# Interleaving the K, indexer, V and Q projection chains of a decoder layer with generators

## The diff under test

The parts become Python generators that stop at each point where they would wait for another engine. `interleave` runs one step of each in turn and so sets the program order. Each generator has its own temporaries and PSUM banks (`mkctx`). In the first stage, two key heads, the indexer key, the V tiles and the next group's four tiles go round together. In the query stage, units run three at a time; a barrier stands between the rotary tables and the first weight load, and the temporaries take over the tables' scratch.

```diff
+    def g_rope_combine(self, out_bf, x_ap, Tx, xb_bf, Txb, ropeP, Cc, Sn, Ttab, Tout, n):
+        pa, Tpa = self.pbank()
+        self.mm(pa[:, 0:n], ropeP, xb_bf, True, True, [Txb, self.Tconst], [Tpa])
+        yield
...
+    def g_rms_T(self, raws, Traws, ones, invn, n):
...
+            self.act(sq[:, 0:n], raw, AF.Square, [Tr], [Tsq])
+            self.mm(pa[:, 0:n], ones, sq[:, 0:n], i == 0, i == len(raws) - 1, [Tsq, self.Tconst], [Tpa])
+        yield
...
+    def interleave(self, items):
+        active = list(items)
+        while active:
+            for it in list(active):
+                gen, ctx = it
+                self._load(ctx)
+                try:
+                    next(gen)
+                except StopIteration:
+                    active.remove(it)
+                self._save(ctx)
...
-                self.tmpf = [(self.f32(512), T(f"tf{i}")) for i in range(6)]
-                self.tmpb = [(self.bf(512), T(f"tb{i}")) for i in range(4)]
+                ctxs = [self.mkctx(3, 2, 0, [1]), self.mkctx(3, 2, 2, [3]), self.mkctx(5, 3, 4, [5])]
+                ctxV = self.mkctx(0, 0, None, [6, 7])
...
-                    parts = (lambda: a_khead(g, 0), lambda: a_khead(g, 1), lambda: a_ik(g), lambda: a_v(g))
-                    for pi_, part in enumerate(parts):
-                        if g + 1 < NG:
-                            a_hT(g + 1, pi_)
-                        part()
+                    items = [(g_khead(g, 0, ctxs[0]), ctxs[0]), (g_khead(g, 1, ctxs[1]), ctxs[1]), (g_ik(g, ctxs[2]), ctxs[2]),
+                             (g_v(g), ctxV)]
+                    if g + 1 < NG:
+                        items.append((g_hT(g + 1), ctxV))
+                    self.interleave(items)
...
+                S.barrier()
+                self.top = b1e_top
+                qctx = [self.mkctx(3, 2, 0, [1]), self.mkctx(3, 2, 2, [3]), self.mkctx(3, 2, 4, [5])]
...
+                def run_batches(mk):
+                    for b0 in range(0, len(mk), 3):
+                        batch = mk[b0:b0 + 3]
+                        self.interleave([(f(qctx[j]), qctx[j]) for j, f in enumerate(batch)])
+
                 for ch in range(2):
                     w, Tw = self.wload(w_in, O_IQ + ch * 512, 512)
...
+                    run_batches([(lambda ctx, pp=pp, half=half, w=w, Tw=Tw, ch=ch: g_iq(w, Tw, pp, ch * 4 + pp, half, ctx))
+                                 for pp in range(4) for half in range(2)])
```

More of the change, by code:

```diff
@@ L357, in rms_T, with mkctx, _load, _save @@
         return sd[:, 0:n], Tsd
+    def g_rope_combine(self, out_bf, x_ap, Tx, xb_bf, Txb, ropeP, Cc, Sn, Ttab, Tout, n):
+        pa, Tpa = self.pbank()
+        self.mm(pa[:, 0:n], ropeP, xb_bf, True, True, [Txb, self.Tconst], [Tpa])
+        yield
+        t1, T1 = self.tmpf[self.tidx % len(self.tmpf)]
+        self.tidx += 1
+        t2, T2 = self.tmpf[self.tidx % len(self.tmpf)]
+        self.tidx += 1
+        self.tt(t1[:, 0:n], x_ap, Cc, ALU.mult, [Tx, Ttab], [T1])
+        self.tt(t2[:, 0:n], pa[:, 0:n], Sn, ALU.mult, [Tpa, Ttab], [T2])
+        self.tt(out_bf, t1[:, 0:n], t2[:, 0:n], ALU.add, [T1, T2], [Tout], eng='gpsimd')
+    def g_rms_T(self, raws, Traws, ones, invn, n):
+        pa, Tpa = self.pbank()
+        for i, (raw, Tr) in enumerate(zip(raws, Traws)):
+            sq, Tsq = self.tmpb[self.bidx % len(self.tmpb)]
+            self.bidx += 1
+            self.act(sq[:, 0:n], raw, AF.Square, [Tr], [Tsq])
+            self.mm(pa[:, 0:n], ones, sq[:, 0:n], i == 0, i == len(raws) - 1, [Tsq, self.Tconst], [Tpa])
+        yield
+        sd, Tsd = self.tmpf[self.tidx % len(self.tmpf)]
+        self.tidx += 1
+        self.act(sd[:, 0:n], pa[:, 0:n], AF.Ln, [Tpa, self.Tconst], [Tsd], bias=self.cols[:, C_EPS:C_EPS + 1], scale=invn)
+        self.act(sd[:, 0:n], sd[:, 0:n], AF.Exp, [Tsd], [Tsd], scale=-0.5)
+        return sd[:, 0:n], Tsd
+    def mkctx(self, nf, nb_, raw_bank, aux_banks):
+        return dict(tmpf=[(self.f32(512), T("cf")) for _ in range(nf)], tmpb=[(self.bf(512), T("cb")) for _ in range(nb_)],
+                    ppool=list(aux_banks), raw=raw_bank, pidx=0, tidx=0, bidx=0)
+    def _load(self, ctx):
+        self.tmpf, self.tmpb, self.ppool = ctx['tmpf'], ctx['tmpb'], ctx['ppool']
+        self.pidx, self.tidx, self.bidx = ctx['pidx'], ctx['tidx'], ctx['bidx']
+    def _save(self, ctx):
+        ctx['pidx'], ctx['tidx'], ctx['bidx'] = self.pidx, self.tidx, self.bidx
+    def interleave(self, items):
[9 more added lines that the diff above has]
+                self._save(ctx)
+    def BK(self, b):
+        return self.psum[:, b, :], self.pT[b]
     def build(self):
@@ L459, in a_hT, with g_khead @@
                     self.make_hT(xall[ti * 128:(ti + 1) * 128, :], gbc, Tg, hTg[:, :, tt_ * 128:(tt_ + 1) * 128], ThTg, ti)
-                def a_khead(g, kvh):
+                def g_khead(g, kvh, ctx):
                     hTg, ThTg = hbufs[g % 2]
@@ L464, in a_khead @@
                     gs = slice(g * 512, (g + 1) * 512)
-                    raw, Traw = self.pbank()
+                    raw, Traw = self.BK(ctx['raw'])
                     self.projT(wkv, Twkv, kvh * 128, 128, hTg, ThTg, raw, Traw)
-                    rstd, Trs = self.rms_T([raw], [Traw], ones, 1.0 / 128, 512)
+                    yield
+                    rstd, Trs = yield from self.g_rms_T([raw], [Traw], ones, 1.0 / 128, 512)
                     kn, Tkn = self.tmpb[self.bidx % len(self.tmpb)]
@@ L470, in a_khead, with g_ik @@
                     self.stt(kn, raw, cols[:, C_GK:C_GK + 1], rstd, ALU.mult, ALU.mult, [Traw, Trs, Tconst], [Tkn])
-                    self.rope_combine(kT[:, kvh, gs], kn, Tkn, kn, Tkn, ropePk, Ct[:, 0, :], St[:, 0, :], Ttb, TkT, 512)
-                def a_ik(g):
+                    yield from self.g_rope_combine(kT[:, kvh, gs], kn, Tkn, kn, Tkn, ropePk, Ct[:, 0, :], St[:, 0, :], Ttb, TkT, 512)
+                def g_ik(g, ctx):
                     hTg, ThTg = hbufs[g % 2]
@@ L476, in a_ik @@
                     gs = slice(g * 512, (g + 1) * 512)
-                    raw, Traw = self.pbank()
+                    raw, Traw = self.BK(ctx['raw'])
                     self.projT(wkv, Twkv, 512, 128, hTg, ThTg, raw, Traw)
[L479 to L482, removed]
+                    yield
+                    ikb, Tikb = self.tmpb[0]
+                    ikf, Tikf = self.tmpf[0]
                     self.copy(ikb, raw, [Traw], [Tikb], eng='scalar')
@@ L486, in a_ik @@
                     self.mm(pm, blk64, ikb, True, True, [Tikb, Tconst], [Tpm])
-                    cen, Tcen = self.tmpf[self.tidx % len(self.tmpf)]
-                    self.tidx += 1
+                    yield
+                    cen, Tcen = self.tmpf[1]
                     self.tt(cen, ikf, pm, ALU.subtract, [Tikf, Tpm], [Tcen])
-                    sq, Tsq = self.tmpb[self.bidx % len(self.tmpb)]
-                    self.bidx += 1
+                    sq, Tsq = self.tmpb[1]
                     self.act(sq, cen, AF.Square, [Tcen], [Tsq])
@@ L494, in a_ik @@
                     self.mm(pv, blk64, sq, True, True, [Tsq, Tconst], [Tpv])
-                    sd, Tsd = self.tmpf[self.tidx % len(self.tmpf)]
-                    self.tidx += 1
+                    yield
+                    sd, Tsd = self.tmpf[2]
                     self.act(sd, pv, AF.Ln, [Tpv, Tconst], [Tsd], bias=cols[:, C_EPS:C_EPS + 1], scale=1.0)
@@ L499, in a_ik, with g_v @@
                     self.tt(cen, cen, sd, ALU.mult, [Tcen, Tsd], [Tcen])
-                    ikn, Tikn = self.tmpb[self.bidx % len(self.tmpb)]
-                    self.bidx += 1
+                    ikn, Tikn = self.tmpb[2]
                     self.ts(ikn, cen, cols[:, C_IKG:C_IKG + 1], cols[:, C_IKB:C_IKB + 1], ALU.mult, ALU.add, [Tcen, Tconst], [Tikn])
-                    self.rope_combine(ikT[:, gs], ikn, Tikn, ikn, Tikn, ropePi, Ct[:, 1, :], St[:, 1, :], Ttb, Tik, 512)
-                def a_v(g):
+                    self.tidx = 3
+                    yield from self.g_rope_combine(ikT[:, gs], ikn, Tikn, ikn, Tikn, ropePi, Ct[:, 1, :], St[:, 1, :], Ttb, Tik, 512)
+                def g_v(g):
                     hTg, ThTg = hbufs[g % 2]
@@ L512, in a_v, with g_hT @@
                         self.copy(Vt[:, ti, :], pvb[:, 0:256], [Tpvb], [TV], eng='scalar')
+                        yield
+                def g_hT(g):
+                    for tt_ in range(4):
+                        a_hT(g, tt_)
+                        yield
                 a_trig(0)
+                self._load(ctxV)
                 for tt_ in range(4):
                     a_hT(0, tt_)
+                self._save(ctxV)
                 for g in range(NG):
@@ L519, in build @@
                         a_trig(g + 1)
-                    parts = (lambda: a_khead(g, 0), lambda: a_khead(g, 1), lambda: a_ik(g), lambda: a_v(g))
-                    for pi_, part in enumerate(parts):
-                        if g + 1 < NG:
```

(33 more changed lines are left out.)

## What the kernel has to compute

```python
def dsa_branch(b_q, b_k, b_v, b_z, i_q, i_k, i_w, positions, ...):
    q = partial_rope(rms_norm(b_q.reshape(bsz, s, B_HEADS, B_HEAD_DIM), q_norm_gain), positions)
    k = partial_rope(rms_norm(b_k.reshape(bsz, s, B_KV_HEADS, B_HEAD_DIM), k_norm_gain), positions)
    v = b_v.reshape(bsz, s, B_KV_HEADS, B_HEAD_DIM)
    iq = partial_rope(i_q.reshape(bsz, s, IDX_HEADS, IDX_DIM), positions)
    ik = partial_rope(layer_norm(i_k, idx_k_ln_gain, idx_k_ln_bias)[:, :, None, :], positions)[:, :, 0]
    ...
    # per block of 128 queries: index scores, top 256 keys, softmax attention over them
```

## The kernel as it stood

| what | value |
|---|---|
| time, median of 2 runs | 3705.51 us |
| the profiled execution's own time | 3728.53 us |
| its span on the slowest core (core 2) | 3727.0 us |
| TensorE / VectorE / ScalarE / GpSimd busy | 66% / 32% / 28% / 7% of the span |
| chain that ended last | TensorE 60%, VectorE 13%, DMA 13%, ScalarE 9%, issue 5% |
| 300 to 400 us (first stage) | TensorE 39.47, VectorE 34.82, ScalarE 38.89 us busy, granted clock 0.66 |
| 1000 to 1100 us (query heads) | TensorE 54.02, VectorE 16.41, ScalarE 14.68 us busy, granted clock 0.64 |
| 1300 to 1500 us (index scores) | TensorE 183.23, VectorE 127.94, ScalarE 103.01 us busy, granted clock 0.56 |

### Profiler output for the unedited kernel

How to read it: one execution, slowest core, us unless ns; L and a number is a source line. 1 busy time by engine, 2 the same in 40 slices (tenths; PEclk the granted TensorE clock), 3 DMA queues, 4 the chain that set the end, 5 groups by cost and what they waited for, 6 DMA issues and landing times.

```text
span 3727.0 us, 29310 instructions; the slowest of 8 cores (3665.7 to 3727.0 us)
## 1 busy us (share of the span) xinstructions
PE 2444.0 (66%) x9480; PEld 939.9 (25%) x9480; DVE 1198.1 (32%) x1530; ACT 1048.0 (28%) x1608; POOL 275.8 (7%) x220
## 2 busy tenths in 40 slices
PE   0443344426557898899989417578586787696878
PEld 0222222212112121221212102233232333242333
DVE  3333333242114657547373570014013010010111
ACT  2334333330114455555555203122022100010000
POOL 0000000002110000000000000100122021211110
PEclk9766666758765665665655758789797898898989
DMA  5111111131110000000000001570522424335257
GB/s 115 53 55 48 48 52 55 33 98 23 23 23 1 1 1 1 1 0 1 1 1 1 0 0 23 92 109 15 91 46 45 68 34 68 49 53 95 41 99 172
DMA packets 113477, 161.68 MB, mean 43 GB/s; under 512 B 9264, under 2 KB 97584, under 8 KB 107568
## 3 DMA queue, kind: packets, MB, share of 16 engines
q0 software_dynamic: 95184, 90.90, 16.6%
q1 hardware_dynamic: 11664, 54.75, 4.7%
q10 hardware_dynamic: 6480, 14.16, 1.1%
HBM read 242.31 MB, written 8.39 MB: 67 GB/s over the span
## 4 chain that ended last, share of the span: by engine, by line
PE 60%; DVE 13%; DMA 13%; ACT 9%; issue 5%; DVEq 0%; POOL 0%; ACTq 0%; POOLq 0%; SPq 0%
PE psum L251 57%; DMA arena<-w_in 7%; ACT arena L225 6%; DVE arena L238 4%; DVE arena L234 3%; PE psum L255 2%; ACT L225 2%; DVE arena L246 2%; DVE arena L228 2%; DMA arena<-w_out 1%; DMA arena<-w_a 1%; DVE arena L235 1%; DVE arena L243 1%; ACT arena L242 1%; DVE arena L232 1%
## 5 line engine op out<-in xcount | busy, mean ns | idle before, releaser
L251 PE MATMUL psum<-arena 128*128 128x512 bf16 (+4 forms) x8664 | 2354.6, 419 | 729.7 <-DMA arena<-w_in 358.2
L251 PEld LDWEIGHTS psum<-arena 128*128 128x128 bf16 (+1 forms) x8664 | 858.1, 103 | 2211.5 <-issue 1586.4
L225 ACT ACTIVATE arena<-psum 128x512 bf16<-128x512 f32 (+2 forms) x1112 | 657.9, 596 | 1725.2 <-PE psum L251 1723.8
L255 PE MATMUL psum<-arena 128*128 128x128 bf16 x816 | 97.2, 309 | 549.8 <-DVE arena L238 406.6
L228 DVE TENSOR_TENSOR arena<-psum,arena 128x512 f32<-128x512 f32 (+1 forms) x248 | 170.0, 690 | 813.2 <-PE psum L251 714.5
L234 DVE TENSOR_SCALAR_CACHE_REDUCE arena<-arena 128x512 bf16<-128x512 f32 (+7 forms) x160 | 418.0, 2613 | 19.5 <-DVE arena L238 0.3
L228 POOL TENSOR_TENSOR arena<-arena 128x512 bf16<-128x512 f32 (+4 forms) x160 | 216.6, 1354 | 1835.4 <-DVE arena L228 1505.0
L255 PEld LDWEIGHTS psum<-arena 128*128 128x128 bf16 x816 | 83.1, 143 | 571.5 <-issue 571.5
L242 ACT ACTIVATE arena<-psum 128x1024 bf16<-128x1024 bf16 (+3 forms) x146 | 98.2, 673 | 424.8 <-PE psum L251 252.4
L225 ACT ACT_TABLE_LOAD x84 | 107.8, 1283 | 268.3 <-PE psum L251 140.1
L228 DVE TENSOR_TENSOR arena<-arena 128x512 f32<-128x512 bf16 (+6 forms) x161 | 98.0, 609 | 261.4 <-ACT arena L225 247.3
(11 more groups left out here) (24 smaller groups left out, 124.1 us busy)
## 6 DMA issues: line engine op xcount, KB each, us to landing
arena<-w_in POOLq DMA_DIRECT2D x29, 2048.0 KB, 18.2
arena<-xall SPq DMA_DIRECT2D x32, 1024.0 KB, 5.8
arena<-xown SPq DMA_DIRECT2D x8, 1024.0 KB, 5.6
arena<-w_mkv POOLq DMA_DIRECT2D x4, 2048.0 KB, 22.9
arena<-w_out POOLq DMA_DIRECT2D x4, 2048.0 KB, 24.2
arena<-xown SPq DMA_DIRECT2D x32, 256.0 KB, 6.7
y<-arena ACTq DMA_DIRECT2D x32, 256.0 KB, 4.8
arena<-w_a POOLq DMA_DIRECT2D x4, 1024.0 KB, 23.6
```

The lines of the kernel that those rows point to most:

```text
L225: return self.S.op('scalar', lambda e: e.activation(out=out, in_=in_, func=func, **kw), reads, writes)
L251: return self.S.op('tensor', lambda e: e.matmul(out, lhsT=lhsT, rhs=rhs, start=start, stop=stop), reads, writes, inc=inc)
L255: return self.S.op('tensor', lambda e: e.transpose(out=out, in_=in_, identity=ident), list(reads) + [self.Tconst], writes, inc=inc)
```

## Timing with the edit

Faster: a run takes 3.5% less time than it did.

The changed kernel takes 3584.97 us (median of 11 runs) beside 3721.99 us of the kernel before (10 runs of the same series). In some executions of either kernel the cores of one die show a lower granted clock and take some per cent longer, and these are left out of all ratios, which leaves only two runs of the first experiment. The ratio is 0.9652, 95% interval 0.9617 to 0.9686: about 3.5% faster, some 129 us.

The account below looks back on a forecast made before the run. The prediction took the kernel to be bound by one dependent chain across ScalarE, VectorE and TensorE, with no engine full. Savings of 95 + 13 + 14 = 122 us gave 3585 us, range 3520 to 3650.

Parts of the forecast that it names:

- the key stage was forecast to give 108 us: Key/value/indexer stage: seven groups save about 95 us together, and the last group about 13.
- the query stage was forecast to give 14 us net: Query projections: heads save some 23 us, indexer queries about 10, less about 19 for an exposed weight load.
- the projections go under the rotary tables: Key stage: three projections, about 5.5 us each, run under the table computation instead of behind it.
- A group was put at about 75 us: Key stage: a token group falls from 88.7 us to about 75, four rounds plus the tail.
- the gain of a group was put at 13.6 us: Key stage: each of seven groups saves 13 to 14 us, about 95 us in all.
- that of the rounds: Key stage: a group's four rounds, each with a tile's serial path, take 28, 12, 18 and 16 us.
- The last group: Key stage: the eighth group, without tiles to prepare, saves about 13 us.
- gaps alone: Query heads: batches of three replace three 3.7 us gaps by one of about 6.5, saving some 23 us.
- a projection's 6.5 us: Query heads: of the 10.2 us a head takes, 6.5 is matmul and 3.7 a gap.
- The gain of the indexer queries: Query stage: the indexer queries save about 10 us.
- The weight load that the new barrier puts in the open: Query stage: the barrier delays the first weight load until the tables are done, losing about 19 us.
- The other side: Both stages: rounds as long as the old parts, exposed load eats query gain; 3690 us; chance 0.22 within 2%.

Follow-up runs that it names:

- the first experiment: Only the key, value and indexer stage interleaved, in the kernel before, query stage untouched: 3626.80 and 3632.66 us, ratio about 0.977.

## Afterwards

### Why the prediction was right in its sum and wrong in its terms

The forecast was 3585 us with a range of 3520 to 3650, and the kernel takes 3584.97 us, so direction and size were right. That they match to the microsecond is luck, twice over. The forecast took 122 us off a kernel of 3705.5 us, and the series measured 129 us by its ratio, from a kernel of before whose median was 3721.99 us. And two errors cancel: on core 2 the key stage was forecast to give 108 us and gave 75.5, the query stage was forecast to give 14 us net and gave 44 (51.3 by the query heads, 9.2 by the indexer queries, less 16.5 for a weight load in the open).

The main cause of the outcome is that dependent chains which had stood one behind the other now overlap, in two places: with the interleaved key stage alone the kernel took about 0.977 of the time of before, with the batched query stage alone 0.9851, and with both 0.9652. In the query heads the overlap also raised TensorE's clock, which is worth 23 of their 51.3 us.

**Key stage, mechanism right.** In the first stage, which makes keys, indexer keys and values in groups of 512 tokens, the forecast said that the projections go under the rotary tables instead of behind them. This was shown by leaving the tables out: in the kernel before that shortens a token group from 88.7 to 70.5 us, in the changed kernel only from 78.5 to 74.9. So 18.2 us of tables in the open have become 3.6. The clock is no rival here, since TensorE's matmuls of a group take 34.6 us before and 35.0 after. Not in the forecast: ScalarE switches less often between square roots and logarithms and so needs two table loads fewer a group, 2.6 us of its time; what they are worth by themselves is open.

**Key stage, size wrong.** A group was put at about 75 us, and took 78.5; the gain of a group was put at 13.6 us, and is 10.2, 72 us in seven groups where 95 were forecast. The mis-sized term is that of the rounds (a round prepares one tile of the next group), 28, 12, 18 and 16 us in the estimate and 27.9, 13.0, 19.5 and 18.3 in the trace. The trace of the fourth shows what the estimate left out: the indexer key's layer norm and the heads' rotary steps on VectorE hold up a rotary matmul, which holds up a V tile in TensorE's order, whose copy stands ahead of the next tile's square on ScalarE, so that the square starts 10 us after the round does. The last group was forecast to give 13 us; what is left of the 75.5 us for it is about 4. Its four V tiles are now spread over the rounds and wait there, where they had run back to back.

What the new order costs beside what it hides was measured without tables: there the interleaved group is 4.4 us longer than the serial one. About 2 us of that are matmuls at a lower granted clock (0.64 to 0.66 against 0.71 to 0.72). For the rest the trace offers a reason, since ScalarE is idle for the 14.7 us of the three projections while the next tile's square is queued behind a V tile's copy. That is argued and not shown; no order with the square ahead of that copy was run. The Trainium skill says in "PSUM — Partial Sum Buffer", "Engine vs sequencer instructions", that ScalarE's, VectorE's and GpSimd's queues are strictly first in, first out, and the trace agrees: without tables, ScalarE waits 15.7 us for the V tile, copies it at 386.71 us and starts the square at 386.99.

**Query heads, a term missing.** The forecast counted gaps alone: three of 3.7 us against one of 6.5 per batch of three heads, 23 us in sixteen heads. Gaps gave about 28 us, as a batch leaves about 5 us. What it left out is TensorE's clock: the same matmuls fell from 102.5 to 79.3 us of busy time, because the granted clock, 0.76 and 0.66 in the two stretches of eight heads before, was 0.84 and 0.81 after. That clock, and not only the chain, was the price of the old order: with useless matmuls put into the gaps of the kernel before, each projection took 3.84 us instead of 6.53 and the heads 132 us instead of 162, at a granted clock of 0.96, though each head's chain of dependent operations was no shorter. The heads thus gave 51.3 us. The step that failed is that a projection's 6.5 us were read as work that stays; they were 3.8 us of work run mostly at the lower of TensorE's two levels, 1.2 GHz instead of 2.4. The Trainium skill says in "TensorE: Matmul & The Clock Gate", "What's actually happening", that the throttled state is the default and activity releases it; the filled gaps agree, 0.96 with them and 0.66 without in the second eight heads.

**Indexer queries and the barrier, right.** The gain of the indexer queries was put at 10 us and is 9.2; TensorE ran there at a granted clock of 0.93 to 0.94 before and 0.92 after, so these are gaps alone. The weight load that the new barrier puts in the open was put at 19 us and is 16.5; with that load issued ahead of the tables the wait is 0.9 us, and the ratio 0.9595.

**The other side.** The forecast's way to no change, 3690 us, was that the rounds would be as long as the old parts, about 85 us a group, and that the exposed load would eat the query gain. (At 85 us seven groups would still give 26 us, so that 3680 us is nearer to that sum.) The groups came to 78.5 us, about a third of the way from 75 to 85, and the exposed load took 16.5 us of the query stage's gain but left 44, since the heads gave twice what was counted.

### What to carry to other kernels

Price a new order by the path of one round through all in-order queues, and look for a short operation that waits for the longest one ahead of the next round's first step: of 18.2 us of tables in each group, 3.6 stayed in the open and 4.4 went back into longer rounds, so that 10.2 were gained. A matmul's duration beside a gap is not a constant: compare it with the fastest of its kind in the trace before it is carried into the sum. When the chain of waits names an operation in a stretch where another engine is busy as long, leave the operation out once before it is shortened: here 17.8 us on the chain were worth 3.6 (one run).

### What the runs showed of the hardware

More matmuls can be faster: 192 whose result nobody reads took 35 us off the kernel, as the granted clock of the query heads rose from 0.76 and 0.66 to 0.96. An order that puts like functions side by side on ScalarE saves table loads: 70 instead of 84 in the changed kernel, of 1.28 us each. A load of 2 MB of weights through GpSimd's queue in the query stage took 13.9 to 18.4 us for the same bytes; that spread is not tied to the change, as 13.9 us stand in the trace with only the query stage changed, 18.4 in that of the kernel before and again in that of the changed kernel without tables.
